# A hybrid decoder layer on eight cores: norm sums taken as squares come, a first gate and up abreast, due times for FFN steps, value copies on ScalarE

**Profiler page.** One profiled execution on the slowest core, in us unless ns is written; L12 is line 12 of the kernel. 1 busy time (PEld: TensorE's weight loads), 2 busy tenths in 40 slices (PEclk: granted clock), 3 DMA queues, 4 the chain that ended last, 5 costly groups with the idle time before them and its releaser, 6 DMA issues.

```text
span 1435.5 us, 23245 instructions; the slowest of 8 cores (1428.5 to 1435.5 us)
## 1 busy us (share of the span) xinstructions
PE 1366.7 (95%) x7553; PEld 681.7 (47%) x7696; DVE 844.7 (59%) x1580; ACT 507.5 (35%) x957; POOL 143.5 (10%) x303
## 2 busy tenths in 40 slices
PE   4999999999999998999989999999999999999996
PEld 1456555544445454445434445444454455555552
DVE  3654444478765756754667764666646754444445
ACT  2321321135723334534453724236335342010123
POOL 1001000000011011011001110110111011000000
PEclk9999999999999999999999999999999999999998
DMA  9689633336486589776456776596867588334303
GB/s 229 108 187 182 117 67 68 69 57 108 84 145 102 84 130 162 131 133 105 85 98 115 123 131 103 103 148 109 139 114 127 90 199 151 67 60 74 67 2 132
DMA packets 44613, 161.57 MB, mean 113 GB/s; under 512 B 5328, under 2 KB 7376, under 8 KB 43216
## 3 DMA queue, kind: packets, MB, share of 16 engines
q0 software_dynamic: 38448, 137.77, 58.0%
q1 hardware_dynamic: 6048, 22.30, 4.6%
HBM read 286.14 MB, written 11.67 MB: 207 GB/s over the span
## 4 chain that ended last, share of the span: by engine, by line
PE 88%; DVE 4%; DMA 4%; issue 2%; ACT 2%; DVEq 0%; SPq 0%; ACTq 0%; POOL 0%; POOLq 0%
PE psb L383 81%; PE psb L517 4%; DMA ring<-f1d 2%; DVE hF L920 2%; PE psb L593 1%; PE psb L557 1%; DMA xT<-x 1%; DVE xT L920 1%; PE psb L571 1%; DMA ring<-f2gu 0%; DVE nmx L1119 0%; ACT R L823 0%; ACT RS L823 0%; ACT sgt L637 0%; DVE R L994 0%
## 5 line engine op out<-in xcount | busy, mean ns | idle before, releaser
L383 PE MATMUL psb<-hF,ring 128*128 128x512 bf16 (+1 forms) x3447 | 663.1, 348 | 17.4 <-DVE hF L920 9.1
L383 PEld LDWEIGHTS psb<-hF,ring 128*128 128x128 bf16 x3520 | 312.6, 98 | 348.8 <-issue 31.7
L383 PE MATMUL psb<-a,ring 128*128 128x512 bf16 (+1 forms) x1722 | 333.0, 348 | 14.1 <-DMA ring<-f1d 6.4
L637 ACT ACTIVATE sgt<-psb 128x512 f32<-128x512 f32 (+1 forms) x220 | 117.0, 533 | 441.3 <-PE psb L383 413.1
L383 PEld LDWEIGHTS psb<-a,ring 128*128 128x128 bf16 x1760 | 157.0, 98 | 176.3 <-issue 19.3
L874 DVE SCALAR_TENSOR_TENSOR sgt<-sgt,psb 128x512 f32<-128x512 f32 (+1 forms) x220 | 133.1, 605 | 165.9 <-ACT sgt L637 164.8
L890 DVE SCALAR_TENSOR_TENSOR xT<-psb,xT 128x512 f32<-128x512 f32 (+1 forms) x240 | 137.5, 605 | 85.6 <-PE psb L383 82.9
L882 DVE TENSOR_TENSOR a<-sgt,psb 128x512 bf16<-128x512 f32 (+1 forms) x220 | 133.4, 606 | 52.2 <-PE psb L383 33.6
L383 PE MATMUL psb<-hM,ring 128*128 128x512 bf16 x625 | 146.4, 379 | 1.3 <-DMA ring<-win 0.5
L383 PEld LDWEIGHTS psb<-hM,ring 128*128 128x128 bf16 x640 | 62.6, 98 | 73.6 <-issue 1.8
L655 ACT ACTIVATE hM<-xT 128x512 f32<-128x512 f32 x80 | 48.8, 632 | 91.2 <-DVE xT L1111 53.8
(11 more groups left out here) (176 smaller groups left out, 1043.8 us busy)
## 6 DMA issues: line engine op xcount, KB each, us to landing
ring<-f1gu POOLq DMA_DIRECT2D x44, 512.0 KB, 8.2
ring<-f2gu POOLq DMA_DIRECT2D x44, 512.0 KB, 6.2
ring<-win POOLq DMA_DIRECT2D x30, 512.0 KB, 7.2
ring<-wout POOLq DMA_DIRECT2D x20, 512.0 KB, 6.4
ring<-wq POOLq DMA_DIRECT2D x20, 512.0 KB, 7.6
ring<-wo POOLq DMA_DIRECT2D x20, 512.0 KB, 6.8
ring<-ck POOLq DMA_DIRECT2D x16, 512.0 KB, 6.7
ring<-cv POOLq DMA_DIRECT2D x16, 512.0 KB, 5.9
```

Of the source, the lines that this page charges most:

```text
L383: ins = self.e.matmul(out, l, r, start=(i == 0), stop=(i == len(pairs) - 1))
L637: e.activation(C.sgt[t_][:, 0:W], C.psb[slot[0]][:, 0:W], AF.Tanh, scale=0.5).then_inc(*self.up("tanh", "t", F, t, fl, b))
```

**Old kernel.**

| what | before |
|---|---|
| time, median of 3 runs | 1436.04 us (1435.83 to 1437.07) |
| time of the profiled execution | 1437.07 us |
| its span, slowest core (cores 1428.5 to 1435.5) | 1435.5 us |
| PE busy | 1366.7 us, 95% |
| DVE busy | 844.7 us, 59% |
| ACT busy | 507.5 us, 35% |
| POOL busy | 143.5 us, 10% |
| granted clock of TensorE, slowest core | 0.99 |
| mean DMA rate | 113 GB/s |

**Reference program.**

```python
x = x + 0.5 * swiglu(rmsnorm(x, ffn1_norm), w_gate, w_up, w_down)     # 1024 -> 2816 -> 1024
h = rmsnorm(x, mix_norm); u_lru, gate, u_pool = split(h @ w_in)
x = x + concat(gelu(gate) * rglru(conv(u_lru)), pool_mixer(u_pool)) @ w_out
x = x + cross_attend(rmsnorm(x, xattn_norm), mem_k, mem_v, wq, wo)    # 4 heads, 256 memory tokens
x = x + 0.5 * swiglu(rmsnorm(x, ffn2_norm), ...)                      # second FFN
y = rmsnorm(x, final_norm)

def rmsnorm(x, g): return x * rsqrt(mean(x * x) + 1e-6) * g
def swiglu(x, wg, wu, wd): return (silu(x @ wg) * (x @ wu)) @ wd
```

**Change tried.** It has five parts. The norm sums of the first block's first norm and of the last block's final norm wait for each square in turn, where they waited for the last two. The first gate and up groups are recorded together, product beside product, in a new function; the two old calls return at once for that step. The FFN yields the landing time of a slab, and ahead of down steps the time of their input too, before it records the steps that use it. The copy of the attention's values out of PSUM goes from VectorE to ScalarE. In the list of strands, sample comes ahead of blocks_b0 and blocks_b1.

```diff
+ONE_BY_ONE = ("F1A0", "ZB1")
+FIRST = (("f1", "A"), 0, 0, "A0")
 class TensorProgram(Program):
...
+    def both(self, F, t, fl, b, w, slot, uslot, nid):
+        C, e, W, f0 = self.C, self.e, BLK[b][1], FCOL[b]
+        self.slab(w)
+        pg, pu = self.room(slot), self.room(uslot)
+        m = w[2][:, :].rearrange("p (s k c) -> p s k c", s=2, k=8)
+        for k in range(8):
+            if k % 2 == 0:
+                e.wait_ge(*self.ev("h", nid, k // 2))
+            one = e.matmul(pg[:, 0:W], m[:, 0, k, :], C.hF[:, k, f0:f0 + W], start=(k == 0), stop=(k == 7))
+            if k == 7:
+                one.then_inc(*self.filled(slot, "gfull", F, t, fl, b))
+            two = e.matmul(pu[:, 0:W], m[:, 1, k, :], C.hF[:, k, f0:f0 + W], start=(k == 0), stop=(k == 7))
+        two.then_inc(*self.filled(uslot, "gu", F, t, fl, b))
...
     def gate(self, F, t, fl, b, w, slot, ti, nid, first):
         C, e, W, f0 = self.C, self.e, BLK[b][1], FCOL[b]
+        if (F, t, fl, b) == FIRST:
+            return
...
     def up_proj(self, F, t, fl, b, w, slot, gslot, ti):
         C, W, f0 = self.C, BLK[b][1], FCOL[b]
+        if (F, t, fl, b) == FIRST:
+            return
...
+        ps = self.room(slot)
+        sb = sq[:, 0:4 * W].bitcast(BF16).rearrange("p (c t) -> p c t", c=8)
+        if nid in ONE_BY_ONE:
+            for c in range(8):
+                e.wait_ge(*self.ev("sq", nid, c))
+                ins = e.matmul(ps[:, 0:W], C.onesm[:], sb[:, c, :], start=(c == 0), stop=(c == 7))
+            ins.then_inc(*self.filled(slot, "sum", nid))
+            return
         e.wait_ge(*self.ev("sq", nid, 6))
         e.wait_ge(*self.ev("sq", nid, 7))
-        ps = self.room(slot)
-        sb = sq[:, 0:4 * W].bitcast(BF16).rearrange("p (c t) -> p c t", c=8)
         self.group(ps[:, 0:W], [(C.onesm[:], sb[:, c, :]) for c in range(8)]).then_inc(*self.filled(slot, "sum", nid))
...
+    def values(self, ai, p, b, h, slots, yfr):
+        C, e = self.C, self.e
+        for f in yfr:
+            e.wait_ge(*self.ev(*f))
+        for dc in range(2):
+            e.wait_ge(*self.full(slots[dc]))
+            e.copy(C.yM8[:, 2 * h + dc, :], C.psb[slots[dc][0]][:, :]).then_inc(*self.taken(slots[dc], "o", b, h, dc))
...
-    def values(self, ai, p, b, h, slots, yfr):
-        C, e = self.C, self.e
-        for f in yfr:
-            e.wait_ge(*self.ev(*f))
-        for dc in range(2):
-            e.wait_ge(*self.full(slots[dc]))
-            e.tensor_copy(C.yM8[:, 2 * h + dc, :], C.psb[slots[dc][0]][:, :]).then_inc(*self.taken(slots[dc], "o", b, h, dc))
...
+            together = (F, t, fl, b) == FIRST
+            if together:
+                u = K.take()
+                E.both(F, t, fl, b, w, g, u, nid_of(fid, b))
+                K.pe(8 * W, max(ready, 0.0))
             E.gate(F, t, fl, b, w, g, ti, nid_of(fid, b), first)
             end = K.pe(8 * W, max(ready, 0.0))
             end = K.dve(0.154 + W / 960.0, K.act(0.17 + W * 0.00083, max(end, free), "tanh"))
             K.give(g, end)
             if b != "S":
                 yield 0.0
-            u = K.take()
+            if not together:
+                u = K.take()
             E.up_proj(F, t, fl, b, w, u, g, ti)
-            end = K.dve(0.154 + W / 960.0, max(K.pe(8 * W), end))
+            end = K.dve(0.154 + W / 960.0, max(K.P if together else K.pe(8 * W), end))
             K.t["a", F, t, fl, b] = K.give(u, end)
...
             for fl in range(head):
                 ws.append(slab(C.W[fid + "gu"][f0 + fl]))
+                yield land(ws[fl])
                 for b in front:
                     for s in hidden(t, fl, b, ws[fl], b == blocks[0]):
...
             for fl in range(nf):
                 w = ws[fl] if fl < head else slab(C.W[fid + "gu"][f0 + fl])
+                if F != ("f1", "A") or t < 2:
+                    yield land(w)
                 for b in back if fl < head else blocks:
                     for s in hidden(t, fl, b, w, b == blocks[0]):
...
             if t < 2:
                 for dp in range(4):
                     w = slab(C.W[fid + "d"][4 * t + dp], 2 * nf * 128)
+                    yield max(land(w), K.when(("a", F, t, nf - 1, blocks[0])))
                     for b in blocks:
...
             else:
                 ws = [slab(C.W[fid + "d"][4 * t + dp], 2 * nf * 128) for dp in range(4)]
                 order = ["S", "B0", "B1"] if F == ("f2", "B") else blocks
+                if F != ("f1", "A"):
+                    yield max(land(ws[0]), K.when(("a", F, t, nf - 1, order[0])))
                 for b in order:
                     for d in range(8):
...
                     vs[h] = (K.take(), K.take())
                     E.values(ais[h], turned(b, k), b, h, vs[h], yfr if h == 0 else [])
                     end = K.pe(2048, K.when(("pt", h)))
-                    K.give(vs[h][0], K.dve(0.69, end))
-                    K.t["o", h] = K.give(vs[h][1], K.dve(0.69))
+                    K.give(vs[h][0], K.act(0.61, end))
+                    K.t["o", h] = K.give(vs[h][1], K.act(0.61))
...
     opening()
     ffns = main()
-    live = [[0.0, i, g] for i, g in enumerate((early(), blocks_a(), mixer_s(), blocks_a1(), stats_b(), blocks_b0(), blocks_b1(), sample(), ffns))]
+    live = [[0.0, i, g] for i, g in enumerate((early(), blocks_a(), mixer_s(), blocks_a1(), stats_b(), sample(), blocks_b0(), blocks_b1(), ffns))]
```

More of the change, by code:

```diff
@@ L308, in load_x, with both @@
     def load_x(self, b): pass
+    def both(self, F, t, fl, b, w, slot, uslot, nid): pass
     def gate(self, F, t, fl, b, w, slot, ti, nid, first): pass
```

**After the run.** The kernel now needs 1.2% less time.

| | before | after |
|---|---|---|
| time, median of 4 runs each | 1436.55 us | 1418.66 us |
| ratio, 95% interval | | 0.9875 (0.9857 to 0.9892) |
| span of the profiled execution, slowest core | 1435.5 us (core 6) | 1416.2 us (core 5) |
| PE busy | 1366.7 us, 95% | 1372.6 us, 97% |
| DVE / ACT busy | 844.7 / 507.5 us | 825.0 / 522.7 us |

What follows compares the result with a forecast made beforehand. TensorE was taken to bound the kernel, busy 95% of the span. About 6 us from both ends and 2 us between them gave 1436 - 6 - 2 = 1428 us, with 1421 to 1435 us in 8 cases of 10.

Steps and rivals of the forecast that it cites:

- TensorE bounds the kernel: Whole kernel: TensorE is busy 95% of the span, so gains come only where it stands still or runs at low clock.
- The opening, 4.1 to 5.3 us: Kernel start: most first-norm sum matmuls hide behind x's arrival, some 2.8 us; up beside gate, 1.3 to 2.5 us more.
- The end, 1.6 us: Final norm at the kernel's end: seven of eight matmuls of a 1.90 us sum get hidden, 1.6 us.
- Between the ends, 2 us: Middle: due times cut TensorE's waits for down weights (6.4 us) and mixer output weights (2.2 us), counted as 2 us.
- The copies, nothing: Attention value copies, VectorE to ScalarE: neither engine sets the pace in those stages, so no gain.
- the bad case: Sample's cache slabs ahead of weights, or TensorE waiting for ScalarE, double 8.6 us of waits: 1439 us; slower, chance 0.07.

**Why the forecast was too small.**

The main cause of the 17.9 us is the order in which the strands' steps stand on the engines. TensorE's pauses (idle time, and matmuls at the low clock) between 480 and 1200 us fell from 25.9 to 14.5 us on a core: 11.4 us. Two of the parts, the due times and the sample's place in the list, change nothing but the order in which walk calls the steps, and without either one alone the kernel took 6.5 and 6.1 us more. The edits of the two ends, which the forecast took for the main part, are worth 4.5 us: with them alone undone the kernel took 1423.11 us instead of 1418.66.

- **TensorE bounds the kernel, and only its pauses can be won: right.** The changes in its pauses and at the two ends add up to 17.6 of the 17.9 us, less 0.6 us in the stretches between.
- **The opening, 4.1 to 5.3 us: right at first, then partly given back.** The forecast had 2.8 us for the sum and 1.3 to 2.5 us for up beside gate. The last matmul of the sum started 2.8 us earlier than before (16.8 against 19.6 us), and the last one of the first up group 5.6 us earlier than with these edits undone (25.8 against 31.4 us). TensorE then met work whose input was not there: on five of six cores it waited 0.9 to 2.0 us for the second slab of gate and up weights, and on all six 0.3 to 2.5 us for the squares of block A1's norm. 2.8 us of the edits' gain were left when the opening was over. The forecast followed the chain to the first up group and not to the next things that TensorE would meet. Another 1.7 us of the opening came from the due times, which put that sum behind 32 FFN matmuls instead of 40 and which the forecast hadn't counted there; the opening differs by up to 1.5 us between executions of one order, so this figure is rough.
- **The end, 1.6 us: right.** One matmul of 0.39 us was left of a sum of 1.90 us, and the time from the last FFN matmul to the end fell by 1.7 us (16.1 to 14.4); with the edits of the ends alone undone it was 16.9 us.
- **Between the ends, 2 us: the step that failed.** It took the waits for weights alone, 8.6 us, as what could be won, and gave the due times a quarter of them. What was won there is 11.4 us. On core 5, waits for VectorE's and ScalarE's results (4.1 us for the down groups' input, 1.2 us for the softmax) were gone as well, and about 3 us (mean of six cores) are matmuls that no longer ran at the 1.2 GHz level. Due times are worth more than was said: without them the kernel took 1425.20 us, 6.5 us more, and the pauses between 480 and 600 us rose from 5.1 to 11.3 us.
- **The copies, nothing: wrong.** With the copies back on VectorE the kernel took 1426.00 us, 7.3 us more; with the copies moved alone, on the kernel before, 1454.87 us, 18 us slower than before. So relief of VectorE can't be the whole of what they do. walk sets the order of all engines from its estimates, and the edit changes the estimates too: the order of the matmuls differs from about 477 us on. Between 480 and 600 us, where the sample's place changes nothing (8.3 us with it alone, as before), the pauses are 8.3 us with neither due times nor copies, 10.6 with the copies alone, 11.3 with all but the due times, 9.2 with all but the copies, and 5.1 with the whole change. Of the kernels run, only those with both are better than before there by more than executions of one order differ.
- **The sample's place had no term of its own, only a part in the bad case: wrong.** Alone it made the kernel 0.35% faster (1431.99 us, ratio 0.9965), and put back it cost 6.1 us. Its attention's last matmul starts near 930 us instead of 1174. Where it ended late, at 1185 us with the copies alone, TensorE waited 3.9 us for a slab of wo and 3.1 us for the norm's products, with no other strand's step in between.
- **The bad case, 1439 us by a worse order,** did not come with the whole change. A worse order can cost more than it allowed for, as the copies alone gave 1454.87 us. But waits of TensorE for ScalarE, which it named, did not grow there. The largest between 800 and 1210 us (core 1) are 4.5 us for slabs of wo, 3.6 us for a norm's products, 3.1 us for sums onto x (xT) and 3.0 us for the down groups' input. Whether cache slabs ahead of wo made its slabs late isn't shown.

Shown are the places of the pauses, what ended them, and what each removal gives back. That the copies act by walk's order is shown for the waits between 530 and 570 us: the order there is another, and with and without the copies moved none of them runs between 501 and 673 us. For the rest it is argued, from the sign that depends on the other parts; no run kept the order and moved the copies, so the effect of the engine by itself is open there. Due times alone weren't run either, nor was the sum's edit apart from that of gate and up.

**What to carry to other kernels.**

Where a scheduler with estimated times sets the order of all engines, an edit is worth what the new order is worth, and a part can have the other sign by itself than beside the rest: the copies alone made this kernel 18 us slower, and without them the whole change lost 7 us. Count all of the bounding engine's pauses as what an order can win or lose, not those alone that carry the name of the thing the edit is meant for. And let a long strand with many short dependent steps end while other strands still have work to stand between them: here that was worth 0.35% by itself and 6.1 us within the change.

**What the runs showed of the hardware.**

A short wait costs more than itself. In the kernel before, the trace's record of the granted clock is at the 1.2 GHz level for 11.5 us of the stretch from 400 to 1300 us (mean of the cores), after for 1.7 us; matmuls of 512 columns that started 0.36 to 0.47 us apart lost 4.1 us there before and 0.9 us after. So some 3 of the 11.4 us of the middle are clock and not waiting. The Trainium skill, "TensorE: Matmul & The Clock Gate", section "Terms", takes the penalty as the time at the low level times the share of pulses left out, half here: that is an estimate of 5.8 us before and 0.9 after; the trace agrees after, and counts less before, where TensorE stood still for 0.6 to 2.2 us of that time, by the starts of its matmuls.

The granted clock of a window is no full record at the start. On core 6 of the changed kernel the window from 20 to 30 us has a granted clock of 1.00, while the core's matmuls between 21.8 and 22.3 us start 0.427 us apart, which is the 1.2 GHz level; the distance of the matmuls is the surer reading there.
